# A hybrid encoder trunk on one core: a third expert weight buffer, written out expert loops, one activation table set, and a new order in front of the inverse

### What is the reference?

```python
def trunk(x, ...):
    for layer in range(2):
        h = rmsnorm(x, norm_mix[layer])
        x = x + (even_mixer(h, ...) if layer == 0 else windowed_gqa(h, ...))
        h = rmsnorm(x, norm_ffn[layer])
        x = x + hier_moe(h, ...)          # 32 experts of 1024 -> 2 x 256 -> 1024
    return rmsnorm(x, norm_final)
```

### Which lines change?

- *Weights.* A third gate/up buffer, its second half in three pieces (units 78 to 85 and 74 to 77, 92 and 93, 98 and 99); expert e uses buffer (e + 2) mod 3 and down buffer (e + 1) mod 2. `xgT` and `yt` move to units 8 to 15. Each half of a gate/up product counts on `e_GU`, and each half's release issues the half of e + 3. In layer 0, gate/up 1 and the first half of 2 are issued once the scan is done, down 0 and the first half of 0 once the delta rule's output is gated (`o_n`), and the second halves of 0 and 2 and down 1 after the stores. In layer 1, gate/up 1 and both down buffers go where gate/up 0 and down went, half of 0 goes after the attention, and the rest of 0 and all of 2 after the stores.
- *Loops.* The expert loops of all five engines are written out; GpSimd's copies of indices fall away.
- *Norms.* ScalarE loads a table set with both Ln and Exp ahead of the norms and of the gates (`load_log_exp`), and all norms take their statistics tile by tile.
- *Inverse.* The first difference stands in front of the q/k products, the decay banks of tiles 0 and 1 in front of their key products, and two of the eight k/v transposes behind each tile's first inverse product, in banks 4 to 7.

```diff
-        gu = [units(18 + 16 * s, 16).rearrange("p (h k n) -> p h k n", h=2, k=KT) for s in range(2)]
+        gu_piece = [[[(18 + 16 * j + 8 * c, 8)] for c in range(2)] for j in range(2)] + \
+                   [[[(78, 8)], [(74, 4), (92, 2), (98, 2)]]]
...
-        xgT = [units(78 + 2 * s, 2).rearrange("p (k t) -> p k t", k=KT) for s in range(2)]
-        yt = [units(74 + 2 * s, 2) for s in range(2)]
+        xgT = [units(12 + 2 * s, 2).rearrange("p (k t) -> p k t", k=KT) for s in range(2)]
+        yt = [units(8 + 2 * s, 2) for s in range(2)]
...
+        def gu_turn(L, e):
+            j = (e + 2) % 3
+            return j, (NPAIR // 3 + (j == 2)) * L + e // 3 + 1
+        def dn_turn(L, e):
+            return (e + 1) % 2, NPAIR // 2 * L + e // 2 + 1
...
@@ sync
+            def load_piece(j, c, src, done):
+                src = src.rearrange("p (h k n) -> p h k n", h=2, k=KT)[:, :, 4 * c:4 * c + 4, :]
+                if len(gu_piece[j][c]) == 1:
+                    sp.dma_start(units(*gu_piece[j][c][0]).rearrange("p (h k n) -> p h k n", h=2, k=4), src)\
+                        .then_inc(done, 16)
+                else:
+                    for (a, n), h, k in zip(gu_piece[j][c], (0, 1, 1), (0, 0, 2)):
+                        sp.dma_start(units(a, n).rearrange("p (k n) -> p k n", k=n), src[:, h, k:k + n, :]).then_inc(done, 16)
...
                 if L == 0:
-                    sp.dma_start(dn[0], w_dn[L, 0, :, :]).then_inc(w_ds[0], 16)
-                load_gate_up(1, w_gu[L, 1, :, :])
+                    load_gate_up(L, 0, (1,))
+                    load_gate_up(L, 2, (1,))
+                    load_down(L, 1)
+                else:
+                    load_gate_up(L, 0, (1,))
+                    load_gate_up(L, 2)
+
+                B = NPAIR * L
+                for e in range(NPAIR - 2):
+                    if e + 3 < NPAIR:
+                        for c in range(2):
+                            sp.wait_ge(e_GU, 2 * (B + e) + 1 + c)
+                            load_gate_up(L, e + 3, (c,))
+                    sp.wait_ge(e_D, B + e + 1)
+                    load_down(L, e + 2)
                 if L == 0:
-                    sp.wait_ge(e_GU, NPAIR - 1)
-                    sp.dma_start(aw[0], w_qkv[0, :, :, :]).then_inc(ld_wc[0], 16)
+                    for s in range(2):
+                        sp.dma_start(aw[s], w_qkv[s, :, :, :]).then_inc(ld_wc[s], 16)
...
             sp.wait_ge(c_o, 2)
-            load_gate_up(0, w_gu[0, 0, :, :])
+            load_gate_up(0, 1)
+            load_gate_up(0, 2, (0,))
+            sp.wait_ge(o_n, NT)
+            load_down(0, 0)
+            load_gate_up(0, 0, (0,))
             moe_loads(0)
-            for s in (1, 2):
-                sp.dma_start(aw[s], w_qkv[s, :, :, :]).then_inc(ld_wc[s], 16)
             sp.wait_ge(e_D, NPAIR)
+            sp.dma_start(aw[2], w_qkv[2, :, :, :]).then_inc(ld_wc[2], 16)
...
             sp.wait_ge(a_pm, 14)
-            load_gate_up(0, w_gu[1, 0, :, :])
-            for s in range(2):
-                sp.dma_start(dn[s], w_dn[1, s, :, :]).then_inc(w_ds[s], 16)
+            load_gate_up(1, 1)
+            for e in range(2):
+                load_down(1, e)
             sp.wait_ge(s_h, 3 * NT)
             routing_loads(1)
+            sp.wait_ge(a_oc, 8)
+            load_gate_up(1, 0, (0,))
             moe_loads(1)
@@ tensor
             pe.wait_ge(n_rs, 1)
-            for n in range(8):
-                src = vT if n < 4 else kT
-                t = n % 4
-                if n == 4:
-                    pe.wait_ge(n_n, 8)
-                if n >= 4:
+            decay_banks(0)
+            decay_banks(1)
+            pe.wait_ge(n_n, 8)
+            key_products(0)
+            key_products(1)
+            for t in range(2, NT):
...
                 chunk_products(pb[t], XX[t], lambda rows, n: eye_c[rows, :]).then_inc(m_t, 1)
+                kv_transposes(2 * t)
+                kv_transposes(2 * t + 1)
...
                     for c in range(2):
-                        pe.wait_ge(w_gs[j % 2][c], (e - j % 2) * 8 + (16 + 8 * B))
-                        i = gate_up_products(pb[2 + j % 2], xgT[j % 2], gu[j % 2], range(4 * c, 4 * c + 4))
-                    i.then_inc(e_GU, 1)
+                        b, turn = gu_turn(L, e)
+                        pe.wait_ge(w_gs[b][c], 16 * len(gu_piece[b][c]) * turn)
+                        gate_up_products(pb[2 + j % 2], xgT[j % 2], gu_of(b), range(4 * c, 4 * c + 4)).then_inc(e_GU, 1)
@@ scalar
+            def load_log_exp():
+                nc.scalar.preload_act_table_set("natural_log_exp_and_others")
+            def norm_tile(n, t):
+                if n:
+                    act.wait_ge(s_x, X_DONE[n] - 8 + 2 * (t + 1))
+                else:
+                    act.wait_ge(ld_yk[t], 16)
+                link(af(JUNK[n], X[:, t, :], ACT.Square, accum_out=ss[:, n, t:t + 1]))
+                if n == 0 and t == 0:
+                    act.wait_ge(ld_c, 16)
+                link(af(lnv[:, n, t:t + 1], ss[:, n, t:t + 1], ACT.Ln, bias=eps_c, scale=LOGD))
+                af(rstd[:, n, t:t + 1], lnv[:, n, t:t + 1], ACT.Exp, scale=-0.5).then_inc(s_rstd, 1)
...
@@ gpsimd
+                for e in range(NPAIR):
+                    if e + 4 < NPAIR:
+                        pool.wait_ge(e_T, B + e + 1)
+                        gather(e + 4, e % 4, gat_i[:, e + 4:e + 5])
+                    pool.wait_ge(e_ya, B + e + 1)
+                    pool.wait_ge(e_yd, B + e + 1)
+                    scatter(e, e, sca_i[:, e:e + 1])
```

More of the change, by code:

```diff
@@ L865, in gate_up_products @@
                         cols = slice(CAP * h, CAP * h + CAP)
-                        i = mm(out[cols, :], xT[:, k, cols], w[:, h, k, :], start=(k == 0), stop=(k == KT - 1))
+                        i = mm(out[cols, :], xT[:, k, cols], w(h, k), start=(k == 0), stop=(k == KT - 1))
                 return i
@@ L1228, in y_copy @@
                     af(yt[j % 2][:, 0:U], pb[5][:, :], ACT.Copy).then_inc(e_ya, 1)
-                def four(i, last=False):
-                    for j in range(4):
-                        e = i * 4 + j
-                        silu(e, j)
-                        if not (last and j == 3):
-                            xT_copy(e + 1, (j + 1) % 4)
-                        actT_copy(e, j)
-                        y_copy(e, j)
-                xT_copy(0, 0)
-                four(0)
-                with act.Fori(1, NPAIR // 4 - 1) as i:
-                    four(i)
-                four(NPAIR // 4 - 1, last=True)
+                xT_copy(0, 0)
+                for e in range(NPAIR):
+                    silu(e, e)
+                    if e + 1 < NPAIR:
+                        xT_copy(e + 1, e + 1)
+                    actT_copy(e, e)
+                    y_copy(e, e)
                 o = ov[L]
@@ L1333, in norm_apply @@
                 for t in tiles:
[L1334 removed]
+                    dve.wait_ge(s_rstd, NT * n + t + 1)
                     v.scalar_tensor_tensor(HTOK[n][:, t, :], X[:, t, :], rstd[:, n, t:t + 1], GAIN[n],
@@ L1649, in y_copy @@
                     v.tensor_copy(yt[j % 2][:, U:2 * U], pb[6][:, :]).then_inc(e_yd, 1)
-                def four(i, last=False):
-                    for j in range(4):
-                        e = i * 4 + j
-                        product(e, j)
-                        if not (last and j == 3):
-                            xT_copy(e + 1, (j + 1) % 4)
-                        y_copy(e, j)
-                xT_copy(0, 0)
-                four(0)
-                later_slots()
-                with dve.Fori(1, NPAIR // 4 - 1) as i:
-                    four(i)
-                four(NPAIR // 4 - 1, last=True)
+                xT_copy(0, 0)
+                for e in range(NPAIR):
+                    product(e, e)
+                    if e + 1 < NPAIR:
+                        xT_copy(e + 1, e + 1)
+                    y_copy(e, e)
+                    if e == 3:
+                        later_slots()
                 o = ov[L]
@@ L1850, in moe @@
                 g_.dma_start(tab_sb, tab_dram[L][:, :]).then_inc(r_val, 16)
-                with pool.Fori(0, NPAIR // 4 - 1) as i:
-                    four(i)
-                four(NPAIR // 4 - 1, last=True)
+                for e in range(NPAIR):
+                    if e + 4 < NPAIR:
[4 more added lines that the diff above has]
+                    scatter(e, e, sca_i[:, e:e + 1])
                 o = ov[L]
```

139 lines of the change are left out of this document (52 added, 87 removed).

### What does the profiler show before the change?

How to read it: one execution, slowest core, us unless ns; L and a number is a source line. 1 busy time by engine, 2 the same in 40 slices (tenths; PEclk the granted TensorE clock), 3 DMA queues, 4 the chain that set the end, 5 groups by cost and what they waited for, 6 DMA issues and landing times.

```text
span 1370.8 us, 15842 instructions
## 1 busy us (share of the span) xinstructions
PE 1128.3 (82%) x6494; PEld 579.1 (42%) x6494; DVE 373.3 (27%) x854; ACT 281.0 (20%) x584; POOL 159.1 (12%) x191
## 2 busy tenths in 40 slices
PE   5999999998998996697777746997799598777770
PEld 3444444665797644332222213464344432222220
DVE  2511220333666413111111113009811311111114
ACT  4111211305201142111111104006623111111113
POOL 0000000242810000411111000000000222111000
PEclk9999999898999997799999988999999599999996
DMA  9111100000003304699999967006000489999974
GB/s 379 74 62 53 72 0 0 0 0 0 3 4 144 125 31 191 252 422 423 421 423 424 424 264 307 0 8 258 1 16 31 175 356 422 422 422 423 424 323 192
DMA packets 40310, 273.13 MB, mean 199 GB/s; under 512 B 8144, under 2 KB 8912, under 8 KB 18032
## 3 DMA queue, kind: packets, MB, share of 16 engines
q1 hardware_dynamic: 30448, 255.20, 45.1%
q0 software_dynamic: 9792, 16.94, 3.4%
HBM read 265.68 MB, written 23.21 MB: 211 GB/s over the span
## 4 chain that ended last, share of the span: by engine, by line
PE 58%; DMA 27%; DVE 7%; ACT 4%; issue 2%; POOL 1%; SPq 0%; DVEq 0%; POOLq 0%; ACTq 0%
DMA arena<-w_dn_dram 21%; PE bank L578 14%; PE bank L817 8%; PE bank L866 6%; PE bank L996 5%; PE bank L874 5%; PE bank L661 4%; DMA arena<-w_gu_dram 3%; PE bank L619 2%; PE bank L626 2%; DVE arena L1718 2%; PE bank L562 1%; PE bank L521 1%; PE bank L808 1%; PE bank L1000 1%
## 5 line engine op out<-in xcount | busy, mean ns | idle before, releaser
L866 PE MATMUL bank<-arena 128*64 128x512 f32 x1024 | 243.5, 623 | 67.9 <-DMA arena<-w_gu_dram 66.2
L578 PE MATMUL bank<-arena 128*128 128x512 f32 x448 | 194.7, 594 | 0.8 <-ACT arena L1088 0.8
L866 PEld LDWEIGHTS bank<-arena 128*64 128x64 f32 x1024 | 75.8, 142 | 232.1 <-issue 166.0
L874 PE MATMUL bank<-arena 128*64 128x512 f32 x512 | 116.9, 598 | 25.2 <-DMA arena<-w_dn_dram 15.1
L578 PEld LDWEIGHTS bank<-arena 128*128 128x128 f32 x448 | 84.8, 190 | 107.8 <-issue 106.8
L817 PE MATMUL bank<-arena 128*128 128x512 f32 x256 | 113.4, 598 | 0.7 <-ACT arena L1297 0.7
L1643 DVE TENSOR_TENSOR arena<-arena,bank 128x256 f32<-128x256 f32 x32 | 13.5, 421 | 298.3 <-ACT arena L1218 298.3
L874 PEld LDWEIGHTS bank<-arena 128*64 128x64 f32 x512 | 37.1, 136 | 84.6 <-issue 52.1
L817 PEld LDWEIGHTS bank<-arena 128*128 128x128 f32 x256 | 48.0, 192 | 56.6 <-issue 55.0
L1218 ACT ACTIVATE arena<-bank 128x256 f32<-128x256 f32 x32 | 12.3, 384 | 288.2 <-PE bank L866 288.2
L996 PE MATMUL bank<-arena 128*128 128x512 f32 x160 | 68.9, 593 | 0.7 <-ACT arena L1088 0.7
(11 more groups left out here) (252 smaller groups left out, 1265.3 us busy)
## 6 DMA issues: line engine op xcount, KB each, us to landing
arena<-w_gu_dram SPq DMA_DIRECT2D x64, 2048.0 KB, 23.9
arena<-w_dn_dram SPq DMA_DIRECT2D x32, 2048.0 KB, 28.3
arena<-w_in_dram SPq DMA_DIRECT2D x7, 2048.0 KB, 7.8
arena<-w_out_dram SPq DMA_DIRECT2D x2, 4096.0 KB, 20.2
arena<-yk_dram SPq DMA_DIRECT2D x16, 512.0 KB, 7.2
arena<-w_qkv_dram SPq DMA_DIRECT2D x3, 2048.0 KB, 17.9
h_dram<-arena SPq DMA_DIRECT2D x8, 512.0 KB, 2.8
arena<-mconst_dram SPq DMA_DIRECT2D x1, 3072.0 KB, 19.1
```

The source lines that it names most:

```text
L578: i = mm(pb[m % 4][:, :], wchunk[c % 3][:, k, (m % 4) * P:(m % 4 + 1) * P], HT[:, k, :], start=(k == 0), stop=(k == KT - 1))
L866: i = mm(out[cols, :], xT[:, k, cols], w[:, h, k, :], start=(k == 0), stop=(k == KT - 1))
L874: i = mm(pb[5 + c][cols, :], aT[:, f, cols], w[:, h, f, c * U:(c + 1) * U], start=(f == 0), stop=(f == 1))
```

### What were the times without the change?

| | us |
|---|---|
| median of three runs | 1374.96 (1371.86 to 1377.98) |
| profiled execution, its own time | 1372.55 |
| its span | 1370.8 |
| TensorE products busy | 1128.3 (82%) |
| VectorE busy | 373.3 (27%) |
| ScalarE busy | 281.0 (20%) |
| GpSimd busy | 159.1 (12%) |

### Did it help?

Run time went down by 3.1%.

| | before | after |
|---|---|---|
| median of four runs each, us | 1374.91 (1371.86 to 1377.98) | 1332.22 (1330.39 to 1335.53) |
| profiled execution's span, us | 1370.8 | 1329.8 |
| TensorE products busy, us | 1128.3 | 1125.2 |
| ScalarE table loads | 38 | 8 |

The ratio is 0.9692 (95% interval 0.9663 to 0.9721): faster, with 1333 predicted.

A forecast was written before the change was run, and what follows sets the result against it. Weight transfers bound the expert stages, TensorE the rest. Savings of 13.0 + 2.5 + 7.7 + 4.2 + 1.4 + 1.2 + 9.5 = 39.5 us off the profiled 1372.55 gave 1333, range 1313 to 1352.

The forecast's parts named there:

- Third buffer and loops: Expert stages: earlier weights, release by halves and no index copy save 6.5 us per layer, 13.0 in all.
- tail: End of an expert stage: 16.2 us from down 14's landing to the end; 7.6 us given back per layer.
- Bytes less tail and clock: Expert stage, per layer: 9.8 us from preloaded bytes, less 7.6 given back at its end and 1.0 for slower clock.
- the scatter's removed copy: After each layer's last expert: GpSimd's index copy goes, saving 0.76 of wait plus 0.18 of copy, 0.9 us.
- TensorE's idle time in one piece of 3 us: Starved expert rounds: one wait before the down product, not three of 1.3; 1.0 us charged per layer.
- Rival (c): Starved expert rounds: clock falls at each down product, 4.1 us per round, 98 in all, 1431; chance 0.04.
- First gather: Before the experts: it lands sooner in layer 0, -2.9 us, and +0.4 in layer 1; together -2.5.
- Table set: Norm tiles in the output projections: one set for Ln and Exp saves 2.6 us at three places, 7.7.
- rival (d): Norms and inverse: the table set does not hold and loads remain, losing 15.8 us, 1349; chance 0.05.
- New order: In front of the inverse: decays run during q/k products, transposes between inverse products; -9.5 us, bounds -6 and -11.
- (a): Expert stages' end: last weights land earlier or out of order, TensorE ends with the last landing; 1316, chance 0.12.
- (b): Expert stages: the third buffer gives nothing since the queue serves the same bytes; 13 more, 1346; chance 0.14.

The follow-up runs named there:

- two_buffers_whole: two_buffers with both halves of the next gate/up weights issued only after the whole gate/up product; 1347.56 us, ratio 0.9816.
- no_table_set: Changed kernel without the common Ln and Exp table set, norm statistics grouped as in the kernel before; 1351.54 us, ratio 0.984.
- old_order: Changed kernel with all k/v transposes and q/k products again ahead of the decay banks, before the inverse; 1338.40 us, ratio 0.9749.
- pipelined: Changed kernel with gate/up of expert e+1 ahead of down of e on TensorE, ScalarE and VectorE; 1329.95 us, ratio 0.9684.
- pipelined_early: pipelined, with SyncE issuing gate/up of e+4 ahead of down of e+2 for the first four experts; 1319.68 us, ratio 0.960.
- two_buffers: Changed kernel with two gate/up buffers and preloads cut to fit, release by halves and written-out loops kept; 1340.29 us, ratio 0.9767.
- pipelined_gate_up_first: pipelined_early, with gate/up of e+4 issued ahead of down of e+2 for all experts; 1331.37 us, ratio 0.9696.

### Why the prediction held, and where its steps were off

The forecast took its 39.5 us off the profiled execution, which lies 2.4 us under the median of its runs. The medians moved by 42.7, so it is partly by this choice of the start that 1333 stands so close to 1332.22.

**Third buffer and loops (13.0 predicted, 10.6 measured).** The mechanism held: queue full, waits only for down weights, tail of 16.0 us against 16.2. Three sizes were off. The first release came not 4.4 but about 3.5 us earlier: SyncE's first issue stands at 544.35, 5.5 behind the start of the first gate/up product, since that half ran partly at the lower clock (granted 0.66 from 538.8 to 544.4), and the whole product ended 3.4 later; two_buffers_whole priced it at 3.4 and 3.7. Bytes less tail and clock (9.8 - 7.6 - 1.0 = 1.2) measured 3.1 in layer 0, as 10.4 - 7.3 and no clock, and in layer 1 2.3, or 4.0 to the end of the last product. And the scatter's removed copy gave 0.3, not 0.9: the last scatter (782.71) still starts 0.76 behind the end of VectorE's last copy, so most of that gap isn't the index copy.

```profile
781.26 0.69 DVE L1684 COPY arena<-bank 128x512 f32<-128x512 f32 x1 [4.67 <-PE bank L913]
...
782.71 0.97 POOL L1847 DMA_INDIRECT yk_dram<-arena  x1 [11.39 <-DVE arena L1684]
```

These parts add up to more than the stage gained; what two_buffers_whole takes over the kernel before (1.9 and 2.2 us to the end of the last product) is the open rest.

**TensorE's idle time in one piece of 3 us** was wrong: in layer 0 gaps of 4.7 to 6.5 alternate with gaps of 0.7 to 1.9, and behind each of the long ones in layer 0 the down product takes 5.4 to 6.5 us instead of 3.65. The Trainium skill's TensorE: Matmul & The Clock Gate, "HAM oscillation — how this bites in real kernels", has this, a wait for weights that makes what follows start cold; here the trace agrees for the long gaps. It cost little, because such a round waits for its transfers anyway; only layer 1's last round (down 14 at 5.14 us) shows it on the path, 1.5 us against the 1.0 charged. In layer 0's last two rounds nothing was lost. That row of layer 1, and another one there, where a gap of 3.03 cost nothing:

```profile
1283.66 5.14 PE L913 MATMUL bank<-arena 128*64 128x512 f32 x16 [3.82 <-DMA arena<-w_dn_dram]
...
1168.85 3.65 PE L913 MATMUL bank<-arena 128*64 128x512 f32 x16 [3.03 <-DMA arena<-w_dn_dram]
```

Rival (c) needed losses of over 3 us in every round. The largest, 2.8 in layer 0 (717.79) and 2.9 in layer 1 (1219.39), came near that, but only 11 of some 20 starved rounds had any. The losses are above the 1.6 that the forecast read off; that loss is 1.8 against the 7.05 us that 32 such products take in one run.

**First gather (2.5; 2.7).** As predicted: issued at 531.80, used at 536.03, 4.2 us against 7.1. No run took it back alone.

**Table set.** The output projections gave 10.0 where 7.7 was said. Per exposed tile the 2.6 was right (4.70 to 2.13); the extra is the clock behind the shorter waits: the transposes of layer 0's first tile and of layer 1's last take 1.09 us after and 1.97 before, and the eight products behind the former 3.60 after and 4.29 before. The norms behind the experts gave 4.1 of 4.2, the start 2.2 against 1.4 (bounds 0 and 2.6), the input projection 1.1 of 1.2. no_table_set confirms it in one piece: some 20 us, where rival (d) had summed 15.8. The working priced loads in idle time alone; behind the shorter gaps the clock also stood higher. The rule of 2.66 us per switch (ScalarE: Activation LUTs, "What ACT_TABLE_LOAD costs", in the Trainium skill) would have given 16 us more than forecast, and the time gives no sign of that.

**New order (9.5; 11.5).** The step that failed is the attribution: the prediction counted 335.4 to 360.4 of the kernel before as VectorE's work, though its granted clock was 0.84 there. old_order shows 5.3 us of the gain without the new order: the 1.3 of the table load, which the prediction had, and 4 of clock, which it had at nothing; what the order itself gave is 6.4, not the 8.2 that remain of 9.5. The loop itself began at 348.9 (349.5 predicted), and ended 1 us or so sooner than that start explains; why, no run shows.

**The convolution** gave 1.3 back, unforeseen: a group of 16 transposes took 3.22 us where it took 1.97 before, behind the same gap of 2.18. Over all ten traces that row is 1.97 in six and 2.93 to 3.22 in four, both of the changed kernel among the four. Kernels with the same code up to that row stand on both sides (pipelined 3.20, pipelined_early 1.97). No edit separates the six from the four, so this part is the luck of where the clock falls; what decides it stays open.

Of the rivals, (a) is refuted by the tail: down 15 landed at 770.0 and its product started at 777.56. (b) is refuted by two_buffers, though the tail that it named takes most of what the buffer brings. Misses of either sign, up to 2.4 us each, cancelled, so the total is closer than its parts.

### What carries over to other kernels?

Where one in-order queue feeds one in-order engine, another prefetch buffer shifts the wait and lengthens what is left to compute after the last landing: look at which piece lands last and what the engine still has to do then, before counting bytes. Where the consumer's order is changed, the issuing engine's waits must be put in the new order of release, and the last pieces in the order in which they are used: the first mistake cost pipelined 10 us against pipelined_early, the second cost pipelined_gate_up_first 12. A gap taken off TensorE's path can be worth more than its length, so read the duration of the product behind it at both ends of a comparison.

### What did the hardware show beyond that?

What a gap costs in clock does not follow from its length alone. Over the down products of all ten traces, every gap of 3.8 us or more cost something, 1.3 to 3.0 us (650.42 and 717.79 above are among the clearest); gaps of 1.9 to 3.5 went either way, 3.65 or up to 5.35 us for the same 16 products (2.00 cost 1.7 and 3.03 nothing in layer 1 of the changed kernel); and of the shorter ones only two cost anything, 1.7 us behind 1.2, the last down product of layer 1 in two_buffers and two_buffers_whole. The 16 transposes of the convolution took 1.97 or 3.22 us behind the same 2.18, in the kernel before and in the changed one:

```profile
286.24 1.97 PE L608 MATMUL bank<-arena 128*128 128x128 f32 x16 [2.18 <-POOL arena L1781]
```

```profile
282.65 3.22 PE L642 MATMUL bank<-arena 128*128 128x128 f32 x16 [2.18 <-POOL arena L1810]
```

The last weights of a stage can come at a trickle: in layer 1 of the changed kernel down 15, issued at 1271.64, landed 16.8 us later, at 1288.4, and from 1285 to 1290 the mean share was 0.07, at 29 GB/s: about what one of sixteen engines gives when it works all the time. Whether it was one engine, the rows don't say. The Trainium skill's DMA: Bandwidth & Descriptors, "Two DMAs through the same engine are not ordered", adds that nothing orders transfers across the sixteen engines; no run here tests that.
